# Two halves of a product interleaved, and eight top-8 rounds moved, in a hybrid decoder layer

### What does this kernel compute?

```python
h = rmsnorm(x, g_pre_mix) * (1 + scale_m) + shift_m
proj = h @ w_in                          # 1024 columns in, 5,720 out: GLA, DSA, indexer, gates
# DSA: keep the 128 best causal keys of each query, by an index score
idx_score = sum_h w[t,h] * relu(qi[t,h] . ki[s] / 8)
_, sel = top_k(where(visible, idx_score, -inf), 128)
o_b = softmax attention over the selected keys, 8 heads of 64
# GLA: chunked gated linear attention, 4 heads -> o_a
mix = sig(g_a) * (o_a @ w_proj_gla) + sig(g_b) * (o_b @ w_proj_dsa)
x = x + gate_m * rmsnorm(mix @ w_out)
h = rmsnorm(x, g_pre_ffn) * (1 + scale_f) + shift_f
# MoE: top-1 group of 4, then top-2 of its 8 experts; expert = gated MLP 1024 -> 256 -> 1024
x = x + gate_f * rmsnorm(moe(h))
```

### What was edited?

Three things change. Eight of the 48 top-8 rounds are taken in the index steps and no longer in the units (28 and 20 in place of 20 and 28), and the rest are dealt out anew among the units. The products (2,0) and (3,0) run as steps 0 to 3 of both, then steps 4 to 7 of both, in one function with the same transposes and router product at the same step counts; VectorE and ScalarE take their results in an order changed to suit. SyncE issues the two gate weights of pair two when steps 0 to 3 of both are done, and the two up weights after the whole of (3,0).

```diff
--- before.py
+++ after.py
@@ -62,8 +62,8 @@
 NONE = 2048.0
 NU = TT * PAIRS
 MOE_G = ("G", "S0")
-INDEX_ROUNDS = (0, 0, 0, 0, 4, 3, 4, 3, 4, 2, 0, 0)
-UNIT_ROUNDS = (5, 2, 3, 2, 3, 2, 2, 1, 2, 2, 2, 2, 0, 0, 0, 0)
+INDEX_ROUNDS = (0, 0, 0, 0, 4, 4, 4, 4, 4, 3, 3, 2)
+UNIT_ROUNDS = (4, 1, 2, 2, 2, 1, 2, 1, 2, 0, 3, 0, 0, 0, 0, 0)
 OV_LOADS = len(range(1, NPAIR, 3))
 WITH_PRODUCT = (0, 2, 4, 5, 6, 8, 9, 10)
 INSIDE = (1, 3, 7, 11)
@@ -798,6 +798,24 @@
                         last.then_inc(out_half_read, 1)
                 last.then_inc(full, 1)
 
+            def out_two(n, turn=None, logits=None):
+
+                split_wait(("out", n))
+                w = parts(("out", n), KD)
+                a = [take_next("A", ("out", tt, n)) for tt in (2, 3)]
+                for part in range(2):
+                    for i in range(2):
+                        for k in range(4 * part, 4 * part + 4):
+                            if turn is not None and (i, k) == (1, 2):
+                                x1_turn(turn)
+                            if logits is not None and (i, k) == (0, 7):
+                                router(logits)
+                            last = out_step(a[i][0], 2 + i, w, k)
+                        if part:
+                            last.then_inc(a[i][1], 1)
+                        elif i:
+                            last.then_inc(out_half_read, 1)
+
             def ranks(tt):
 
                 o = take("O", ("ranks", tt))
@@ -860,8 +878,7 @@
             out_half(1, 0, turn=0)
             out_half(1, 1, logits=0)
             ranks(0)
-            out_half(2, 0, turn=1)
-            out_half(3, 0, logits=1)
+            out_two(0, turn=1, logits=1)
             ranks(1)
             out_half(2, 1)
             out_half(3, 1, turn=2)
@@ -1096,15 +1113,18 @@
             down(0, 0, 0)
             down(0, 1, 1)
 
+            sp.wait_ge(out_half_read, 1)
+            for q in range(2):
+                sp.dma_start(gu_sets[1][q][:, 0:2048], weg_v[2 + q]).then_inc(we_in[1], 16)
             product_done(sp, ("out", 0))
-            gate_up(1, 0, 2)
-            gate_up(1, 1, 3)
+            for q in range(2):
+                sp.dma_start(gu_sets[1][q][:, 2048:4096], weu_v[2 + q]).then_inc(we_in[1], 16)
             def third_gate_up(n):
                 for q in range(2):
                     src = (weg_v, weu_v)[n]
                     sp.dma_start(gu_sets[2][q][:, 2048 * n:2048 * (n + 1)], src[4 + q]).then_inc(we_in[2], 16)
 
-            sp.wait_ge(out_half_read, 1)
+            sp.wait_ge(out_half_read, 2)
             third_gate_up(0)
             down(1, 0, 2)
             filled(sp, ("out", TT - 1, 1))
@@ -1668,8 +1688,8 @@
             out_squares(1, 1)
             out_root(1)
             x1_part(1)
+            store_rows(1)
             out_squares(2, 0)
-            store_rows(1)
             out_squares(3, 0)
             out_squares(2, 1)
             out_root(2)
@@ -2271,8 +2291,8 @@
             position(0)
             turned(1)
             root_x1(1)
+            route(1)
             out_scaled(2, 0)
-            route(1)
             out_scaled(3, 0)
             position(1)
             for tt in range(2):
```

### What does the profiler show before the change?

The page is one execution under the profiler, slowest core; times in us unless marked ns, Lnnn a source line. Parts: engine busy times, 40 slices in busy tenths (PEclk is TensorE's granted clock), DMA queues, the critical chain, the costliest instruction groups (busy, mean ns, idle before and its releaser), DMA issues.

```text
span 745.5 us, 9614 instructions
## 1 busy us (share of the span) xinstructions
PE 674.3 (90%) x3403; PEld 428.9 (58%) x3403; DVE 407.0 (55%) x866; ACT 293.6 (39%) x542; POOL 92.9 (12%) x150
## 2 busy tenths in 40 slices
PE   1899999989999899999999999989899979788885
PEld 0348766667677677778777888843333323233322
DVE  2354049998888876686767735635342112111127
ACT  5144346543867487421335343531212212111114
POOL 3042314020001110000000000130221211111100
PEclk9999999999999999999999999999999989999998
DMA  8960204032030300775776292999999999999992
GB/s 332 404 188 1 91 23 122 1 113 95 19 113 2 106 8 1 307 276 193 264 313 226 85 366 92 419 377 416 420 419 419 420 418 420 419 421 413 415 363 114
DMA packets 50319, 179.27 MB, mean 240 GB/s; under 512 B 9641, under 2 KB 13844, under 8 KB 36446
## 3 DMA queue, kind: packets, MB, share of 16 engines
q1 hardware_dynamic: 44502, 166.78, 57.1%
q0 software_dynamic: 4752, 8.18, 3.1%
q10 hardware_dynamic: 1016, 3.68, 1.3%
HBM read 174.13 MB, written 12.59 MB: 250 GB/s over the span
## 4 chain that ended last, share of the span: by engine, by line
PE 45%; DVE 25%; DMA 9%; issue 8%; ACT 7%; SPq 6%; DVEq 0%; POOL 0%; ACTq 0%; POOLq 0%; PEldq 0%
PE psA L501 6%; PE psS L916 6%; PE psA L503 6%; PE psA L502 6%; PE psA L945 4%; SPq L1131 4%; DVE mk_mem L1913 4%; PE psG L916 4%; DVE m L1912 4%; PE psA L496 3%; DMA arena<-in_w_e_up_dram 2%; DVE gla_mem L1881 2%; DVE arena_r L1867 2%; DMA y_dram<-sig_mem,tables 2%; ACT arena_r L1377 2%
## 5 line engine op out<-in xcount | busy, mean ns | idle before, releaser
L501 PE MATMUL psA<-arena_r 128*128 128x512 f32 x320 | 128.6, 402 | 0.0
L503 PE MATMUL psA<-arena_r 128*128 128x512 f32 x320 | 124.9, 390 | 0.0
L502 PE MATMUL psA<-arena_r 128*128 128x512 f32 x320 | 124.8, 390 | 0.0
L916 PE MATMUL psS<-arena,kv 128*64 128x512 f32 x224 | 63.0, 647 | 10.6 <-issue 8.6
L501 PEld LDWEIGHTS psA<-arena_r 128*128 128x128 f32 x320 | 60.1, 188 | 20.6 <-issue 8.9
L503 PEld LDWEIGHTS psA<-arena_r 128*128 128x128 f32 x320 | 60.1, 188 | 13.2
L502 PEld LDWEIGHTS psA<-arena_r 128*128 128x128 f32 x320 | 60.2, 188 | 11.5
L1867 DVE TENSOR_TENSOR arena_r<-arena,arena_r 128x1024 fp32r<-128x1024 f32 (+1 forms) x37 | 61.4, 1685 | 8.4 <-ACT arena_r L1377 7.5
L916 PE MATMUL psG<-arena,kv 128*64 128x512 f32 x208 | 58.4, 612 | 4.5 <-issue 4.2
L1377 ACT CAST arena_r<-arena 128x1024 fp32r<-128x1024 f32 (+1 forms) x34 | 49.9, 1498 | 17.3 <-DMA arena<-in_w_in_dram 9.1
L2389 DVE TENSOR_TENSOR sig_mem<-sig_mem,psS 128x256 f32<-128x256 f32 x8 | 4.9, 615 | 81.3 <-ACT sig_mem L1713 81.3
(11 more groups left out here) (455 smaller groups left out, 1305.4 us busy)
## 6 DMA issues: line engine op xcount, KB each, us to landing
arena<-in_w_e_gate_dram SPq DMA_DIRECT2D x24, 1024.0 KB, 17.2
arena<-in_w_e_up_dram SPq DMA_DIRECT2D x24, 1024.0 KB, 19.6
arena<-in_w_in_dram SPq DMA_DIRECT2D x10, 2048.0 KB, 8.0
arena<-in_w_e_down_dram SPq DMA_DIRECT2D x12, 1024.0 KB, 19.8
gvs<-in_w_ada_dram SPq DMA_DIRECT2D x11, 1024.0 KB, 6.9
qs_mem<-in_w_e_down_dram SPq DMA_DIRECT2D x10, 1024.0 KB, 23.1
arena<-in_w_ada_dram SPq DMA_DIRECT2D x4, 2048.0 KB, 16.4
mk_mem<-in_w_ada_dram SPq DMA_DIRECT2D x5, 1024.0 KB, 10.6
```

The costliest lines, as they stand in the source:

```text
L501: nc.tensor.matmul(acc, lhs[0], rhs[0], start=start, stop=False)
L502: nc.tensor.matmul(acc, lhs[0], rhs[1], start=False, stop=False)
L503: return nc.tensor.matmul(acc, lhs[1], rhs[0], start=False, stop=stop)
L916: last = nc.tensor.matmul(ps[g][64 * q:64 * q + 64, :].rearrange("p (g f) -> p g f", g=2), h2g[:, b, k, 64 * q:64 * q + 64], gu, start=(k ...
```

### What were the times without the change?

| what | value |
|---|---|
| time, median of 3 runs | 749.06 us (fastest 748.77) |
| profiled execution | 747.37 us, span 745.5 us |
| busy over the span | PE 674.3 us (90%), DVE 407.0 us (55%), ACT 293.6 us (39%) |
| chain that ended last | PE 45%, DVE 25%, DMA 9%, issue 8% |
| DMA | 179.27 MB; over 410 GB/s in nearly all slices from 503 to 708 us |
| 120 to 140 us | PE busy 20.00 of 20, DVE 18.82 |
| 140 to 150 us | PE busy 10.00 of 10, DVE 9.76 |
| 150 to 160 us | PE busy 9.28 of 10, DVE 9.32 |
| 160 to 170 us | PE busy 7.90 of 10, DVE 9.08 |
| 230 to 290 us | PE busy 54.88 of 60, DVE 48.20 |
| 310 to 430 us | PE busy 118.12 of 120 |
| first weights of pair two issued | 462.78 us |
| store of the last normalised rows issued | 485.85 us, landing after 3.56 us |

### What was expected?

It took VectorE to bound the start up to unit 0's first probabilities, then TensorE, nearly always busy from 180 to 430 us. 749 + 7.5 (delay) - 3.5 (units) + 0 (half products) = 753 us, range 748 to 758 us.

### What happened to the run time?

Slower: a run takes 1.1% more time than it did.

| | before | after |
|---|---|---|
| time, median of 4 runs each | 748.91 us | 756.14 us (754.4 to 757.63) |
| ratio, 95% interval | | 1.0114 [1.0089, 1.0139] |
| span of the profiled execution | 745.5 us | 755.3 us |

The change makes the kernel slower by 1.1%, about 8.5 us by the ratio. One of the four runs before took 1138.71 us; the ratio is of the fast runs alone. TensorE has the same work, so where it falls behind can be read from the start of the same instruction in both traces.

A forecast was written before the change was run, and what follows sets the result against it.

The forecast's parts named there:

- The delay: Index stage: eight moved rounds of 1.24 us make first transposes 9.9 us later; 7.5 us new TensorE idle before 180 us.
- The relief: Attention units: fewer rounds shorten waits after VectorE; about 2.5 us back in units 0 and 1, about 3.5 us elsewhere.
- The other outcome that it named: Early wait mostly absorbed, lighter units remove most TensorE idle there: sum -3 us, 746 us; no chance of its own given.
- The step that failed: Half products: (2,0) ends later, its bank may come free about 0.5 us late; part taken as 0, give or take 1 us.
- the early load: Pair two's gate weights, 2 MB, leave some 5 us earlier but only lengthen a 1.5 us queue gap; counted within the 0.

The follow-up runs named there:

- lighter units alone: Kernel before with the new unit rounds, index steps as before, eight of 16 rounds of query tile 2 left out, so no candidate; ratio 0.9918.
- The products alone: Kernel after with the old rounds in index steps and units, so interleaved products, changed reader order and early gate weights against the kernel before; ratio 1.0040.

### Why the prediction had the direction and missed half of the loss

The prediction said 753 us, 4 us slower; measured were 756.14 against 748.91 us. It had the first of two causes nearly right and put the second at zero.

**Main cause: eight top-8 rounds ahead of the first attention probabilities, about 4.9 us.** Up to those probabilities VectorE has hardly a gap, and TensorE already waited for them. With the rounds dealt anew and nothing else changed, the kernel took 1.0066 times as long [1.0040, 1.0092], 3.0 to 6.9 us; the prediction had +4 us for them. The size is right, but it was reckoned wholly as idle time of TensorE, and that is not what the traces show:

- The delay. Predicted: 8 rounds of 1.24 us, less two that leave units 0 and 1, makes 7.5 us of new idle time. (Of the 1.8 us in two waits that it read for the first probabilities, 1.0 us is at unit 0; the other wait comes later.) The scores of attention unit 2 did come 8.3 us later (9.9 us, less the 1.6 us by which that execution was late at unit 0). But only 5.0 us of it are idle time, 6.0 us and no longer 1.0 us between units 0 and 2; in the other 3.3 us the same 62 matmuls are busy for 16.4 us and no longer 13.2 us, with a granted clock of 0.77 from 160 to 170 us and 0.89 from 170 to 180 us.
- The relief. Predicted: 2.5 us in units 0 and 1, already taken off the delay, and 3.5 us in the other units, 6.0 us in all. With the lighter units alone (eight rounds of one tile left out) the kernel was 6.1 us faster (0.9918 [0.9887, 0.9949]). This was right. The 4.9 us above and these 6.1 us together put the whole delay at 11.0 us, give or take 3 us, where the prediction had 8 x 1.24 = 9.9 us.
- What is left of the two. At the first expert load the kernel after is 7.0 us behind, counted from unit 0. Its idle time has grown by 1.9 us (by 0.5 us in the kernel with the rounds alone), since the lighter units give most of the early idle time back. The busy time of the same 1431 matmuls has grown by 5.1 us (5.2 us with the rounds alone). In the three traced kernels with the new rounds these matmuls are busy for 264.0 to 264.3 us, in the other five for 258.7 to 260.7 us. In the timed runs the mean granted clock over the span was 0.9715 with the rounds alone (10 runs) and 0.9773 before (29 runs), and 0.977 with the lighter units alone. An estimate from these means: where a slow stretch costs half of its length, 0.9773 less 0.9715 is 0.58% of 750 us, 4.4 us, nearly the whole 4.9 us if TensorE is the limit in those stretches.

So the prediction's +4 us came near the 4.9 us partly by luck: it had no term for a slower clock, and more idle time than was left. The other outcome that it named, 746 us because the early wait is mostly absorbed, did not come about: at unit 2 the lag was 8.3 us.

Moving the rounds of index steps 9 to 11 behind the splits that stand there did not help (1.0068 [1.0043, 1.0093]): the 4.2 us wait for a split became a 4.2 us wait for the probabilities and a 2.1 us wait for a scores' bank.

**The step that failed: zero, give or take 1 us, for the interleaved products; measured 3.0 us.** The two interleaved products, (2,0) and (3,0), are those of row tiles 2 and 3 in the first column half. The prediction saw that (2,0) ends later and said that its bank may come free 0.5 us late, and then took 0 for the part. It did not ask when the second product of the pair takes its bank. Interleaved, product (3,0) starts after four steps and no longer after eight, while VectorE still has to empty product (1,1) out of the same bank. TensorE waits 1.98 us there and 0.76 us for the bank of (2,0), 2.7 us in all. The products alone cost 3.0 us (1.0040 [1.0016, 1.0064]), with that same wait in the trace. With product (3,0) in a bank that is free at the time the wait and the loss were both gone: 1.0007 [0.9987, 1.0027]. The Trainium skill, page "Perfetto Trace Analysis", section "Matmuls", says that independent matmul groups should rotate through different banks so that emptying one overlaps the next group; this case agrees, since two banks are too few once two groups are open together, and a third brings the time back.

**Right: the early load is worth nothing that can be measured.** The prediction said that sending the two gate weights of the second expert pair earlier only lengthens a gap ahead of a store. Those 2 MB left 5.1 us earlier relative to the stage, but the later loads stand in the queue behind the store of the last normalised rows. The gap up to that store, counted as time at full traffic, grew from about 1.5 to about 6.8 us, and from the store to the load of the y rows both kernels took 228.09 us. With the interleaved products and the load put back to its old place the ratio was 1.0028 [1.0007, 1.0049], not distinguishable from 1.0040 [1.0016, 1.0064].

The two causes add up: 1.0066 x 1.0040 = 1.0106, against 1.0114 [1.0089, 1.0139] measured. What stays open is why the clock falls in these places, and exactly how much of the first cause it is: the split above is counted from the traces, and no run here holds the clock fixed.

### What carries over to other kernels?

When two accumulations are interleaved, both buffers are held from the first step of the second one to the last step of the first one: check for each when its last reader is done, not only when its product ends. Work moved between two stages is priced twice, at the operation that the next engine waits for in the stage that gets it, and by a run without it in the stage that loses it. When a lag is explained, compare idle time and busy time of the same instructions in both traces: here the idle time nearly evened out, and the longer busy time of the same matmuls stayed. A transfer that leaves earlier helps only if what is issued behind it in the same queue can leave earlier too.

### What did the hardware show that was not expected?

The waits at unit 0 came with a slower TensorE clock, a second cost that the count of idle time does not hold. In the kernel after the matmuls of one product stand 0.23 us apart up to 161.9 us and 0.43 us apart from 162.3 us, about 1 us after the end of a wait of 4.2 us, which is the 1.2 GHz level in place of 2.4. From 250 to 258 us the new rounds alone and the kernel after both show 0.57, while lighter units alone show 1.00 from 250 to 270 us and 0.91 from 230 to 250 us. The Trainium skill, page "Perfetto Trace Analysis", section "Matmul Optimizations", says that the matmul engine scales its power with its utilisation and that matmuls should therefore run back to back; the stretch after the 4.2 us wait agrees. But the kernel before had more idle time from 250 to 270 us (PE busy 17.59 us, after 18.55 us) at a clock of 1.00, so idle time within a stretch does not by itself tell its clock.

The clock also separates executions. Of the eight profiled executions three had a granted clock of 0.83 from 30 to 40 us and reached unit 0 at 153.0 to 153.7 us; the other five had 1.00 and reached it at 151.4 to 152.5 us. The three are the kernel after and the two experiments with the new rounds in the index steps; the other five have the index steps as before. Yet their instructions do not differ before about 121 us; the cause is not known, and whether it is chance is not shown. If it goes with the new rounds, up to 2 us of their 4.9 us arise there, ahead of the first moved round. A lag between two traces is therefore counted from a point ahead of the change.
